# S5 running sums: two 264-column scans a half block in place of eight of 64 columns

**Trace summary.** The page is one execution under the profiler, slowest core; times in us unless marked ns, Lnnn a source line. Parts: engine busy times, 40 slices in busy tenths (PEclk is TensorE's granted clock), DMA queues, the critical chain, the costliest instruction groups (busy, mean ns, idle before and its releaser), DMA issues.

```text
span 3292.6 us, 48294 instructions; the slowest of 8 cores (3242.0 to 3292.6 us)
## 1 busy us (share of the span) xinstructions
PE 2812.8 (85%) x16451; PEld 1392.3 (42%) x16451; DVE 1319.2 (40%) x2552; ACT 1081.5 (33%) x1977; POOL 1028.8 (31%) x1162
## 2 busy tenths in 40 slices
PE   1355798778998789999987899999999999987899
PEld 1244344434544344444443344444444444433454
DVE  4787155524343343411124444443434344432301
ACT  3423331331313322222144352525253535333220
POOL 3454363524525253524140120304040403023140
PEclk9666899989999899999999999999999999998899
DMA  9978586868668696755453434435454545343343
GB/s 133 168 124 152 154 226 186 219 183 229 196 160 234 187 245 166 240 158 201 165 183 126 154 116 144 176 132 187 145 178 144 180 141 179 130 157 87 87 138 134
DMA packets 170602, 546.65 MB, mean 166 GB/s; under 512 B 25244, under 2 KB 93116, under 8 KB 127804
## 3 DMA queue, kind: packets, MB, share of 16 engines
q1 hardware_dynamic: 114476, 498.21, 46.5%
q0 software_dynamic: 51152, 45.09, 11.0%
q10 hardware_dynamic: 4736, 0.26, 0.2%
HBM read 539.26 MB, written 96.14 MB: 193 GB/s over the span
## 4 chain that ended last, share of the span: by engine, by line
PE 71%; DMA 10%; DVE 7%; issue 5%; ACT 4%; POOL 2%; SPq 2%; DVEq 0%; ACTq 0%; POOLq 0%
PE bank L1292 25%; PE bank L1282 22%; PE bank L1302 6%; PE bank L1313 5%; PE bank L1323 4%; DMA trb<-sTr 3%; DMA W<-wup 3%; DMA xst<-xp 2%; DVE Gs L1643 1%; PE bank L1351 1%; PE bank L1273 1%; PE bank L1363 1%; PE bank L2190 1%; ACT HN L1449 1%; DVE Hm L1652 1%
## 5 line engine op out<-in xcount | busy, mean ns | idle before, releaser
L1282 PE MATMUL bank<-XT,W 128*128 128x512 bf16 x4096 | 962.9, 389 | 49.6 <-DMA W<-wup 23.2
L1292 PE MATMUL bank<-W,Hh 128*128 128x512 bf16 x4096 | 947.4, 385 | 1.2 <-DVE HNt L1700 1.0
L1878 POOL TENSOR_TENSOR Hh<-Hh 128x512 bf16<-128x512 bf16 x512 | 540.6, 1058 | 839.1 <-ACT Hh L1509 838.0
L1282 PEld LDWEIGHTS bank<-XT,W 128*128 128x128 bf16 x4096 | 393.3, 100 | 511.2 <-issue 108.7
L1292 PEld LDWEIGHTS bank<-W,Hh 128*128 128x128 bf16 x4096 | 391.3, 99 | 456.9 <-issue 42.1
L1509 ACT ACTIVATE Hh<-bank 128x512 bf16<-128x512 f32 x512 | 306.1, 598 | 770.6 <-PE bank L1282 769.0
L1755 DVE TENSOR_TENSOR scf<-bank,bias 128x512 f32<-128x512 f32 x248 | 160.4, 685 | 324.8 <-PE bank L1351 320.4
L1568 ACT ACTIVATE exb<-scf 128x512 bf16<-128x512 f32 x248 | 152.1, 628 | 259.7 <-DVE scf L1755 170.0
L1302 PE MATMUL bank<-W,XTg 128*128 128x512 bf16 x1024 | 229.0, 386 | 7.2 <-DVE HNt L1700 3.9
L1643 DVE TENSOR_TENSOR_SCAN Gs<-tA,Gs,rho 128x64 f32<-128x64 f32 x512 | 211.1, 475 | 0.0
L1802 POOL TENSOR_SCALAR rstd<-ssq 128x4 f32<-128x4 f32 x24 | 5.5, 228 | 627.3 <-ACT HNt L1494 626.5
(11 more groups left out here) (348 smaller groups left out, 2920.1 us busy)
## 6 DMA issues: line engine op xcount, KB each, us to landing
W<-wup SPq DMA_DIRECT2D x128, 1024.0 KB, 6.6
W<-wdn SPq DMA_DIRECT2D x128, 1024.0 KB, 5.3
W<-wglu SPq DMA_DIRECT2D x32, 1024.0 KB, 7.2
W<-wkvq SPq DMA_DIRECT2D x27, 1024.0 KB, 5.2
wyb<-sWy SPq DMA_DIRECT2D x48, 384.0 KB, 8.4
wup<-w_up POOLq DMA_DIRECT2D x16, 1024.0 KB, 14.9
wdn<-w_down POOLq DMA_DIRECT2D x16, 1024.0 KB, 12.7
R<-xp SPq DMA_DIRECT2D x8, 2048.0 KB, 16.2
```

Source lines behind the costliest of these rows:

```text
L1282: ins = e.matmul(m.banks[b][:, 0:512], lhsT=W[:, kt, (ft % 4) * 128:(ft % 4 + 1) * 128], rhs=m.XT[:, kt, :], start=(kt == 0), stop=(kt == 7))
L1292: ins = e.matmul(m.banks[b][:, 0:512], lhsT=m.Hh[:, ft, r * 128:(r + 1) * 128], rhs=W[:, f, :], start=(ft == 0), stop=(ft == 31))
L1878: e.tensor_tensor(out=m.Hh[:, ft, :], in0=m.Hh[:, ft, :], in1=m.Hh[:, ft, :], op=ALU.mult).then_inc(*S["squared"].up((l, u, ft)))
```

**Timings so far.**

- time, median of 3 runs: 3282.67 us (3279.46 to 3364.22)
- profiled execution, its own time: 3294.16 us
- its span, slowest core (all cores): 3292.6 us (3242.0 to 3292.6)
- busy: TensorE matmul: 2812.8 us, 85%
- busy: VectorE: 1319.2 us, 40%
- busy: ScalarE: 1081.5 us, 33%
- busy: GpSimd: 1028.8 us, 31%
- VectorE scans, line 1643: 512, 211.1 us, mean 475 ns (shortest 314, median 325, longest 3403)
- mean granted TensorE clock, this core: 0.937

**Reference program.**

```python
def s5_mixer(u, h0_re, h0_im, ...):
    uf = u.astype(F32).reshape(bsz, length, N_GROUPS, GROUP_SIZE)
    ab_re, ab_im, bb_re, bb_im = s5_discretize(a_re, a_im, log_dt, b_re, b_im)
    bu_re = jnp.einsum('blgc,gnc->blgn', uf, bb_re)
    bu_im = jnp.einsum('blgc,gnc->blgn', uf, bb_im)
    ...
    # h[t] = ab * h[t-1] + bu[t], complex, over the 2048 positions
    _, _, xr, xi = lax.associative_scan(_ssm_combine, (a_seq_re, a_seq_im, bu_re, bu_im), axis=1)
    y = (jnp.einsum('blgn,gcn->blgc', xr, c_re) - jnp.einsum('blgn,gcn->blgc', xi, c_im))
    y = y.reshape(bsz, length, D_MODEL) + d_skip * u
    z = jax.nn.gelu(y).astype(u.dtype) @ w_glu
    ...
```

**Patch.** The four groups of a half block are laid end to end in rows of 66 columns for each sequence, so `tA` and `Gs` become [128, 2, 4, 66]. Column 0 of each group is zero, column 1 holds the starting state, columns 2 to 65 the inputs. A table RT [128, 4, 66] holds the decay of each group in columns 2 to 65, zero in column 0 and one in column 1. A single scan of 4 x 66 = 264 columns then does four groups: at each column it computes (state + input) x decay, so the zero clears the state of the group before and the one lets the starting state in. A half block has two scans in place of eight. ScalarE fills RT with a copy of 256 columns for each half block (`rt`, 64 in all); GpSimd sets its columns 0 and 1 once. The list of steps has one scan step for a half block in place of four, and one new `rt` step. To make room, `Hpart` is gone (a live buffer of the same shape is used), `Hre` and `Him` lie in `Gs`, and `RT` and `ssg` lie over buffers that are dead by then.

```diff
-        self.tA = [sb("tA%d" % i, [128, 4, 2, 64], F32) for i in range(2)]
+        self.xin = [sb("tA%d" % i, [128, 2, 4, 66], F32) for i in range(2)]
+        self.tA = [t[:].rearrange("p s g k -> p g s k") for t in self.xin]
         self.tB = sb("tB", [128, 4, 2, 64], F32)
-        self.Gs = [sb("Gs%d" % i, [128, 4, 2, 65], F32) for i in range(2)]
+        self.run = [sb("Gs%d" % i, [128, 2, 4, 66], F32) for i in range(2)]
+        self.Gs = [t[:].rearrange("p s g k -> p g s k") for t in self.run]
+        self.RT = [sb("RT1", [128, 4, 66], F32)]
...
-            S += [("ut", g)] + into(g, 0) + [("tabe", g + 1, 0)] + into(g, 1) + [("tabe", g + 1, 1)]
+            S += [("ut", g), ("rt", g, 0), ("rt", g, 1)] + into(g, 0) + [("tabe", g + 1, 0)] + into(g, 1) + [("tabe", g + 1, 1)]
         S += ([] if first else [("y", g - 1, 1), ("tabw", g, 1)]) + ([] if last else [("tabt", g + 1, 0), ("tabt", g + 1, 1)])
-        S += [("scan", g, 0, 0), ("scan", g, 0, 1)] + ([] if last else [("ut", g + 1)]) + [("scan", g, 0, 2), ("scan", g, 0, 3), ("m", g, 0)]
+        S += ([] if last else [("ut", g + 1)]) + [("scan", g, 0), ("m", g, 0)]
         S += ([] if first else [("ge", g - 1)]) + [("du", g)]
         if not last:
-            S += into(g + 1, 0) + ([("tabe", g + 2, 0)] if g % 8 < 6 else [])
-        S += [("scan", g, 1, 0), ("scan", g, 1, 1), ("y", g, 0)] + ([] if last else [("tabw", g + 1, 0)]) + [("scan", g, 1, 2), ("scan", g, 1, 3), ("m", g, 1)]
+            S += into(g + 1, 0) + [("rt", g + 1, 0)] + ([("tabe", g + 2, 0)] if g % 8 < 6 else [])
+        S += [("scan", g, 1), ("y", g, 0)] + ([] if last else [("tabw", g + 1, 0)]) + [("m", g, 1)]
         if not last:
-            S += into(g + 1, 1) + ([("tabe", g + 2, 1)] if g % 8 < 6 else [])
+            S += into(g + 1, 1) + [("rt", g + 1, 1)] + ([("tabe", g + 2, 1)] if g % 8 < 6 else [])
...
+    def act_rt(self, e, w, g, h):
+
+        m, S = self.m, self.S
+        gi = (g % 8) * 8 + 4 * h
+        if g:
+            w.wait_ge(*S["scanned"].at((g - 1, h)))
+        else:
+            w.wait_ge(*S["act_setup"].at("turn64"))
+            w.wait_ge(*S["dve_setup"].at("coefs"))
+        e.copy(out=m.RT[h][:, :, 2:66], in_=ins_b(m.rho[:, gi:gi + 4], 2, 64)).then_inc(*S["rt_made"].up((g, h)))
...
-    def dve_scan(self, e, w, g, h, q):
-        m, S = self.m, self.S
-        gi = (g % 8) * 8 + 4 * h + q
-        G = m.Gs[h]
+    def dve_scan(self, e, w, g, h):
+
+        m, S = self.m, self.S
+        G, x, rho = m.run[h], m.xin[h], m.RT[h][:].rearrange("p g k -> p (g k)")
         w.wait_ge(*S["x_begun"].at((g, h)))
-        w.wait_ge(*S["act_setup"].at("rho"))
+        w.wait_ge(*S["rt_made"].at((g, h)))
         if g:
             w.wait_ge(*S["g_end"].at((g - 1, h)))
+        else:
+            w.wait_ge(*S["pool_set"].at("rt%d" % h))
         for s in range(2):
-            e.tensor_tensor_scan(out=G[:, q, s, 1:65], data0=m.tA[h][:, q, s, :], data1=m.rho[:, gi:gi + 1].to_broadcast([128, 64]), initial=G[:, q, s, 0:1],
-                                 op0=ALU.add, op1=ALU.mult).then_inc(*S["scanned"].up((g, h, q)))
+            e.tensor_tensor_scan(out=G[:, s].rearrange("p g k -> p (g k)"), data0=x[:, s].rearrange("p g k -> p (g k)"), data1=rho, initial=m.mhalf[:, 0:1],
+                                 op0=ALU.add, op1=ALU.mult).then_inc(*S["scanned"].up((g, h)))
...
-            e.tensor_tensor(out=m.Hm[h][:, k].rearrange("p g (s k) -> p g s k", s=2), in0=m.Gs[h][:, :, :, 0:64], in1=ins_b(self.table(key, g, h), 2, 2), op=ALU.mult).then_inc(*S["m_made"].up((g, h)))
+            e.tensor_tensor(out=m.Hm[h][:, k].rearrange("p g (s k) -> p g s k", s=2), in0=m.Gs[h][:, :, :, 1:65], in1=ins_b(self.table(key, g, h), 2, 2), op=ALU.mult).then_inc(*S["m_made"].up((g, h)))
...
-        e.tensor_tensor(out=m.tA[h][:], in0=m.tA[h][:], in1=m.tB[:], op=ALU.add).then_inc(*S["x_summed"].up((g, h)))
+        if not g:
...
+            e.memset(m.RT[h][:, :, 0], 0.0).then_inc(*S["pool_set"].up())
+            e.memset(m.RT[h][:, :, 1], 1.0).then_inc(*S["pool_set"].up())
+            e.memset(m.tA[h][:, :, :, 0], 0.0).then_inc(*S["pool_set"].up("rt%d" % h))
+        xs = m.tA[h][:, :, :, 2:66]
+        e.tensor_tensor(out=xs, in0=xs, in1=m.tB[:], op=ALU.add).then_inc(*S["x_summed"].up((g, h)))
...
-        e.tensor_copy(out=m.Gs[h][:, :, :, 0], in_=m.H0[:, :, gi:gi + 4].rearrange("p s g -> p g s")).then_inc(*S["x_begun"].up((g, h)))
+        e.tensor_copy(out=m.tA[h][:, :, :, 1], in_=m.H0[:, :, gi:gi + 4].rearrange("p s g -> p g s")).then_inc(*S["x_begun"].up((g, h)))
```

More of the change, by code:

```diff
@@ L251, in lay_out @@
         self.yt = sb("yt", [128, 8, 128], F32)
-        self.H0, self.Gend, self.Hfin, self.Hpart = [sb(n, [128, 2, NG], F32) for n in ("H0", "Gend", "Hfin", "Hpart")]
-        self.Hre, self.Him = [sb(n, [64, 2, 64], F32) for n in ("Hre", "Him")]
+        self.H0, self.Gend, self.Hfin = [sb(n, [128, 2, NG], F32) for n in ("H0", "Gend", "Hfin")]
+        gs0 = self.run[0][0:64].rearrange("p s g k -> p (s g k)")
+        self.Hre, self.Him = [gs0[:, i * 128:(i + 1) * 128].rearrange("p (s g) -> p s g", s=2) for i in range(2)]
         self.ssqc = sb("ssqc", [128, 8], F32)
         self.rstdc = sb("rstdc", [128, 8], F32)
+        dead_mask = self.top
         self.mask2 = sb("mask2", [128, 128], F32)
+        self.ramp = sb("ramp", [128, 64], F32)
+        self.TH = sb("TH", [128, NG], F32)
+        self.quarter = sb("quarter", [128, 1], F32)
+        dead_ar = self.top
+        self.AR, self.AI, self.DT, self.XR = [sb(n, [128, NG], F32) for n in ("AR", "AI", "DT", "XR")]
         self.sgn = sb("sgn", [128, 1], F32)
[L259 to L262, removed]
+        self.A1i, self.Ht1, self.Ht2 = [sb(n, [128, NG], F32) for n in ("A1i", "Ht1", "Ht2")]
         dead_a2 = self.top
@@ L269, in lay_out @@
         self.sXT = self.nc.alloc_sbuf_tensor_at("sXT_l0", [128, 8, 64], BF16, offset=self.sb_base + dead_a2)
-        self.ssg = self.nc.alloc_sbuf_tensor_at("ssg_l0", [64, 256], F32, offset=self.sb_base + dead_ar)
+        self.ssg = self.nc.alloc_sbuf_tensor_at("ssg_l0", [64, 256], F32, offset=self.sb_base + dead_mask)
+        self.RT.insert(0, self.nc.alloc_sbuf_tensor_at("RT0", [128, 4, 66], F32, offset=self.sb_base + dead_ar))
         self.top = mark
@@ L1378, in act_prompt @@
     def act_prompt(self, e, w):
-        do = {"vt": self.act_vt, "sbo": self.act_sbo, "sut": self.act_sut, "sh0": self.act_sh0, "sy": self.act_sy, "sge": self.act_sge, "sho": self.act_sho, "sgl": self.act_sgl, "sn": self.act_sn,
+        do = {"rt": self.act_rt, "vt": self.act_vt, "sbo": self.act_sbo, "sut": self.act_sut, "sh0": self.act_sh0, "sy": self.act_sy, "sge": self.act_sge, "sho": self.act_sho, "sgl": self.act_sgl, "sn": self.act_sn,
               "sup": self.act_sup, "skv": self.act_skv, "sq": self.act_sq, "sqn": self.act_sqn, "skt": self.act_skt, "sqt": self.act_sqt, "snw": self.act_snw, "skk": self.act_skk, "ssc": self.act_ssc,
@@ L1631, in dve_x @@
             w.wait_ge(*S["x_summed"].at((g, 0) if h else (g - 1, 1)))
-        e.tensor_tensor(out=m.tB[:] if k else m.tA[h][:], in0=xv, in1=ins_b(self.table("S" if k else "C", g, h), 2, 2), op=ALU.mult).then_inc(*S["x_weighed"].up((g, h, k)))
-    def dve_scan(self, e, w, g, h, q):
+        e.tensor_tensor(out=m.tB[:] if k else m.tA[h][:, :, :, 2:66], in0=xv, in1=ins_b(self.table("S" if k else "C", g, h), 2, 2), op=ALU.mult).then_inc(*S["x_weighed"].up((g, h, k)))
+    def dve_scan(self, e, w, g, h):
         m, S = self.m, self.S
-        gi = (g % 8) * 8 + 4 * h + q
-        G = m.Gs[h]
+        G, x, rho = m.run[h], m.xin[h], m.RT[h][:].rearrange("p g k -> p (g k)")
         w.wait_ge(*S["x_begun"].at((g, h)))
-        w.wait_ge(*S["act_setup"].at("rho"))
+        w.wait_ge(*S["rt_made"].at((g, h)))
         if g:
             w.wait_ge(*S["g_end"].at((g - 1, h)))
+        else:
+            w.wait_ge(*S["pool_set"].at("rt%d" % h))
         for s in range(2):
-            e.tensor_tensor_scan(out=G[:, q, s, 1:65], data0=m.tA[h][:, q, s, :], data1=m.rho[:, gi:gi + 1].to_broadcast([128, 64]), initial=G[:, q, s, 0:1],
-                                 op0=ALU.add, op1=ALU.mult).then_inc(*S["scanned"].up((g, h, q)))
+            e.tensor_tensor_scan(out=G[:, s].rearrange("p g k -> p (g k)"), data0=x[:, s].rearrange("p g k -> p (g k)"), data1=rho, initial=m.mhalf[:, 0:1],
+                                 op0=ALU.add, op1=ALU.mult).then_inc(*S["scanned"].up((g, h)))
     def dve_m(self, e, w, g, h):
         m, S = self.m, self.S
-        w.wait_ge(*S["scanned"].at((g, h, 3)))
+        w.wait_ge(*S["scanned"].at((g, h)))
         if g:
@@ L1673, in dve_cy @@
             w.wait_ge(*S["dve_setup"].at("gains"))
-        e.tensor_tensor(out=m.Hpart[:], in0=m.Gend[:], in1=ins_b(cr[:], 1, 2), op=ALU.mult).then_inc(*S["state_part"].up())
+        part = m.Hfin if c < 3 else m.H0
```

(14 more changed lines are left out.)

**Outcome.** The kernel now needs 0.81% less time.

The changed kernel takes 3259.09 us (median of 6 runs) against 3281.91 us; the ratio is 0.9919, 95% interval 0.9901 to 0.9937. That is 22.8 us less by the medians, within the range given. Medians here are over all runs of a kernel; in some runs of every kernel the cores of a die show a lower granted clock and the time is longer, and ratios, intervals, means and scatters leave those runs out. Timed once more on another chip the ratio was 0.9932 (0.9905 to 0.9959).

What follows compares the result with a forecast made beforehand. VectorE was taken as the busiest engine before the MLP phase, TensorE later. Scans save 11 us, fewer stalls and a shorter backlog some six, copies nothing: 17 us less, 3283 to 3266 us, range 3236 to 3296.

Steps and rivals of the forecast that it cites:

- where it acts: Before the MLP phase VectorE, busy 70.7 of 80 us, is relieved; later TensorE is busiest and VectorE's savings mostly vanish.
- the price of a scan: A 264-column scan on VectorE takes between 0.53 and 1.09 us, estimated 0.8: 3.2 us a block instead of 4.2.
- waiting behind GpSimd stays about as it is: VectorE's scans still wait behind GpSimd, 1.06 us extra in the other group of four scans, about unchanged.
- the sum: Whole kernel: 11 us from scans on the chain plus some six from other waits, 17 us less, 3283 to 3266 us.
- fewer stalls and a shorter backlog: Some six microseconds more come off, partly where table transfers land late (11.4% of the chain).
- the copies are off the path: 64 added ScalarE copies of 256 columns, 0.39 us each, 25 us in all, run one half block ahead of use.
- The other side: Rotation-table prefetch starts later relative to first use; transfers cost a fifth more, 22 us, scans gain nothing: 3300 us.

**Why the time came out within the range, and which step was wrong.**

**The main cause.** The kernel became 0.8% faster (3281.9 to 3259.1 us) because blocks 0 to 7, where VectorE and not TensorE sets the pace, got shorter: their last scan moved from 315.1 to 291.0 us. Two parts of the change do that, and each alone gives about two thirds of it. The new order of the step list, with eight short scans still in place, moved that point to 298.2 us and the whole time by a ratio of 0.9941 (0.9919 to 0.9962), some 19 us. The long scans, in exactly the old order, moved it to 299 to 300 us; the mean span of the cores fell by 12.8 us of 3256.6, but the slowest core's ratio of 0.9984 (0.9961 to 1.0008) can't be told from 1. The new layout, the table of decays and ScalarE's copies, with short scans in the old order, gave 1.0006 (0.9983 to 1.0029): nothing that can be measured. On the mean span of the cores the order alone is worth 18.8 us, long scans alone 12.8 us, both 25.0 us. By these figures they overlap by 6.6 us, but the runs scatter by 4 to 5 us, and the run with the order alone has three of them, so the overlap is not certain.

**Right: where it acts.** The forecast read that VectorE was busy 70.7 of 80 us in the opening and that the scan line had 29 us of the chain there. The end of the opening came 24.1 us sooner.

**Right, a little high: the price of a scan.** The forecast put a scan of 264 columns between 0.53 and 1.09 us and took 0.8. Two of them back to back take 1.42 us, 0.71 each, so a block pays 2.8 us for what took 16 x 0.265 = 4.2 us. The saving is 1.4 us a block, not 1.0; with long scans in place of short ones in the old order, the mean distance from one block to the next (the period) fell by 1.9 us, from 26.5 to 24.6. The scans were also held less behind GpSimd (0.67 us a block in place of 1.95), and other waits of VectorE took part of that back. From 325 ns for 64 columns and 758 ns for 264, a column costs (758 - 325) / 200 = 2.17 ns and the rest of an instruction 186 ns, if the length grows evenly between the two. A multiply of 512 columns takes 680 ns and one of 256 columns 424 ns, 1.0 ns a column. A price of twice the multiply's is what the Trainium skill says in "DVE: opcode table, instruction layouts, handler registers and perf-mode slots", section 6 (half throughput for this scan), and the trace agrees. By that line the extra eight columns cost 17 ns. Back to back, where the lengths overlap, merging four instructions into one saves 4 x 0.265 - 0.71 = 0.35 us.

**Wrong: "waiting behind GpSimd stays about as it is".** This is the step that failed. The forecast spoke of the scans' own waits only, took the changed list of steps as a matter of prefetch distance, and gave its order no other price. In the old order a step of the table building that waits for TensorE (`W2a`) stood between the scan and the multiply after it. VectorE idled before it for 0.8 to 1.2 us a block with short scans and 1.8 us with long ones, GpSimd started its long product in that gap, and the multiply was held for 4.2 to 5.0 us a block. In the new order the multiply goes first and isn't held at all. From the kernel before to the changed one, scans, multiply and table products together were held 7.6 us a block and then 5.8 us, so the waiting did not stay as it was.

The larger part of what VectorE wins by it is the idle time, not the hold. The hold mostly moves: the products of the table building (`R`) are held 4.7 us a block in place of the multiply. With short scans in both orders, the held time fell from 6.5 to 5.7 us, the waits before `W2a` from 1.2 us to nothing, and the period from 26.5 to 23.7 us. With long scans in both, the held time did not fall (5.5 and 5.8 us), the waits before `W2a` went from 1.8 us to nothing, and the period went from 24.6 to 23.0 us. The rest of the 2.8 us with short scans (about 0.8 us) are other waits of VectorE, among them that before the output sum, which fell from 0.6 to 0.1 us. This split is read from the traces: the runs exchanged the whole order, and none moved `W2a` alone. A third list, with the long scans in the old places and two steps more in a block, fits it: `W2a` came behind the multiply and waited 0.4 us a block, the multiply wasn't held, the period was 23.8 us and the ratio of the whole time 0.9928.

The Trainium skill, "SBUF — State Buffer", section "SBUF: two separate sides", says that a VectorE instruction with two SBUF inputs and a GpSimd instruction that reads SBUF exclude each other from a shared port pair: whichever starts first has it for the whole instruction, and the other blocks fully. The trace agrees, and the hold went on over several instructions: the multiply that started 0.14 us after GpSimd's product lasted 4.62 us in place of 0.69, over three GpSimd instructions of 2.18, 1.09 and 1.08 us, to the first gap between them.

**Right by luck: the sum.** 17 us were forecast: 11 us for the scans, a quarter of their 43 us of the chain of waits, and six more for fewer stalls and a shorter backlog, for which no working was given; 22.8 us were measured. Long scans alone give 9 to 12 us by the means of the slowest core on two chips (3275.4 to 3266.5 us, 3281.1 to 3269.1 us). Within the 11 us the stages were mis-sized: a quarter of the opening's 29 us is 7 us, and long scans alone ended the opening 15 to 16 us sooner; a quarter of the later 14 us is 3.5 us, and with short scans in the opening and long ones behind it the time could not be told from that with short scans everywhere (ratios 0.993 and 0.9941). The total came into the range because a cause that was not in the sum, the order, filled it.

**Right: the copies are off the path.** 64 copies of 403 ns on ScalarE, with the new layout and short scans in the old order, left the time at a ratio of 1.0006 (0.9983 to 1.0029).

**The other side did not come.** The strongest case against was that table transfers start later relative to their use and hold the chain for a fifth more, 22 us, while the scans gain nothing (3283 + 22 is 3305 us, where the forecast wrote 3300). Their share of the chain of 980 us rose from 11.4% to 12.5%, which is 11 us. The transfers do come closer to their use: VectorE's wait for them rose from 139.0 to 185.8 us in the slowest core. But TensorE's wait behind it fell, from 36.2 to 28.8 us. That VectorE had less queued up when a table landed is the likely reason; no run isolates it. The wait of VectorE for transfers, and the matmul behind it that waits in turn, before, then after:

```profile
DVE tA L1632 <- DMA trb<-sTr: 139.0, 13, 17.2
...
PE bank L1237 <- DVE tA L1632: 36.2, 7, 9.0
```
```profile
DVE tA L1651 <- DMA trb<-sTr: 185.8, 17, 19.8
...
PE bank L1245 <- DVE tA L1651: 28.8, 10, 5.7
```

**Not foreseen: the dip behind the opening.** Of the 24.1 us, 9.6 are left when the first up projection starts. The transfers of the opening now fill a shorter time (DMA share 0.95 from 200 to 300 us, 0.72 before), the inputs of the next chunk land late, and in the gated projection TensorE waits once for 16.3 us. Much of the delay stands on SyncE's queue, ahead of those inputs: its 16 stores of final states took 9.1 us to issue before and 16.5 us after (median of the cores), and the inputs were issued only then. On the slowest core, the stores, the first input and the wait:

```profile
300.12 7.81 SPq L2113 DMA_DIRECT2D sre_s<-Hko  x8
307.97 9.50 SPq L2113 DMA_DIRECT2D sim_s<-Hko  x8
317.52 2.62 SPq L1051 DMA_DIRECT2D xst<-xp  x4
...
333.14 3.57 PE L1310 MATMUL bank<-W,XTg 128*128 128x512 bf16 x8 [16.32 <-DVE HNt L1722]
```

By the fourth up projection 21.7 us are back. Moving four 1 MB weight conversions out of the opening into the first up projection brought the issue of those stores back to 8.3 us and started that projection 15.4 us sooner, but the kernel took 3263.5 us (ratio 0.9946, 0.9927 to 0.9965), no less than with the change alone. So that dip is due to the opening's own transfers. What it costs at the end stays open, as the run moved the load and didn't remove it: the first down projection began 12.1 us later. Why the later stages give the dip back was not isolated either. From the first to the fourth up projection the span is 587.7 us before, 580.0 with long scans in the old order, 578.6 with short ones in the new, 575.4 with both. That suggests that a lighter VectorE and the order both take part, but these are single traces, and the cores of one trace differ by up to 30 us.

**What to carry to other kernels.**

When an edit also changes how many steps a list has, price the new order by itself: look in the timeline at where a step that waits for TensorE stands in VectorE's list, and which instruction of VectorE starts just after a long one of GpSimd. An instruction that lasts several times its undisturbed length (4.62 against 0.69 us) is a wait that the page counts as busy time, so the stage of a busy engine can get shorter by order alone (26.5 to 23.7 us a block here). Removing such a hold in one place can bring it back in another: add the holds up over a whole block before and after. To separate the two, hold the list exactly and verify that it is the same: padding the list to about its old length did not restore it, and that run gave the whole gain, as if the order did nothing.

**What was not expected of the hardware.**

A scan over 264 columns took 758 ns where four over 64 columns took 1060 ns back to back: by these two lengths of one instruction (325 and 758 ns) the scan's column costs 2.17 ns, twice the 1.0 ns of a multiply, and 186 ns of an instruction's length do not depend on its columns. A multiply of VectorE that started behind GpSimd was held over three GpSimd instructions in a row, 4.62 us in place of 0.69. GpSimd's instructions are held too: its product `du` lasted 2.18 us when it started ahead of VectorE's multiply and 2.58 us when it started behind it. The same 16 stores on SyncE's queue took 9.1 us to issue before, 16.5 us with the change and 8.3 us with four 1 MB conversions moved out of the opening.
